# The first RMSNorm of a two-layer streaming encoder: sums of squares per token on ScalarE, evictions of x by two engines, small vectors from ScalarE's queue

**Trace summary.** How to read it: one execution, slowest core, us unless ns; L and a number is a source line. 1 busy time by engine, 2 the same in 40 slices (tenths; PEclk the granted TensorE clock), 3 DMA queues, 4 the chain that set the end, 5 groups by cost and what they waited for, 6 DMA issues and landing times.

```text
span 1541.6 us, 26228 instructions
## 1 busy us (share of the span) xinstructions
PE 1487.1 (96%) x10223; PEld 1445.8 (94%) x10223; DVE 980.2 (64%) x1754; ACT 566.4 (37%) x989; POOL 185.2 (12%) x196
## 2 busy tenths in 40 slices
PE   5999999999999999999998989999999999999997
PEld 5999889899999999999998967799999999999997
DVE  6345676548666666766677478626866666666656
ACT  4141475434323232333334157524433323232323
POOL 5002130120000000000023000021100000000000
PEclk9999999999999999999999989999999999999999
DMA  6422222532221221122204410021222222222102
GB/s 211 128 83 82 86 86 86 193 110 83 82 79 58 82 82 53 56 82 82 82 1 116 120 50 1 8 88 55 83 82 82 82 82 82 68 68 82 54 1 93
DMA packets 103638, 122.59 MB, mean 80 GB/s; under 512 B 12211, under 2 KB 96121, under 8 KB 103305
## 3 DMA queue, kind: packets, MB, share of 16 engines
q1 hardware_dynamic: 103576, 121.76, 24.4%
HBM read 109.89 MB, written 11.95 MB: 79 GB/s over the span
## 4 chain that ended last, share of the span: by engine, by line
PE 92%; DVE 6%; ACT 1%; issue 1%; DMA 0%; SPq 0%; DVEq 0%; ACTq 0%
PE ps L362 54%; PE ps L541 18%; PE ps L387 5%; PE ps L1791 3%; PE ps L1022 2%; DVE x_lo L451 2%; PE ps L1007 1%; PE ps L373 1%; PE ps L1300 1%; PE ps L987 1%; PE ps L1823 1%; DVE w_lo L349 1%; PE ps L1836 1%; DVE seq_states L2032 1%; DVE x_res L505 0%
## 5 line engine op out<-in xcount | busy, mean ns | idle before, releaser
L362 PE MATMUL ps<-x_hi,w_hi 128*128 128x320 f32 x1904 | 436.4, 310 | 12.4 <-DVE x_lo L451 6.9
L362 PE MATMUL ps<-x_lo,w_hi 128*128 128x320 f32 x1904 | 435.0, 310 | 0.0
L362 PE MATMUL ps<-x_hi,w_lo 128*128 128x320 f32 x1904 | 434.5, 309 | 0.0
L362 PEld LDWEIGHTS ps<-x_hi,w_hi 128*128 128x128 f32 x1904 | 318.9, 188 | 14.6 <-DVE w_lo L349 5.3
L362 PEld LDWEIGHTS ps<-x_lo,w_hi 128*128 128x128 f32 x1904 | 319.4, 188 | 0.0
L362 PEld LDWEIGHTS ps<-x_hi,w_lo 128*128 128x128 f32 x1904 | 319.3, 188 | 0.0
L342 ACT ACTIVATE w_hi<-w_raw 128x1024 fp32r<-128x1024 f32 x139 | 146.5, 1060 | 442.2 <-PE ps L362 393.1
L505 DVE TENSOR_TENSOR x_res<-x_res,ps 128x640 f32<-128x640 f32 x184 | 147.1, 817 | 121.0 <-PE ps L362 64.2
L349 DVE TENSOR_TENSOR w_lo<-w_raw,w_hi 128x1024 fp32r<-128x1024 f32 x139 | 172.4, 1245 | 29.6 <-ACT w_hi L342 22.2
L822 POOL TENSOR_TENSOR tail_cols<-up_rows,ones 128x4 f32 (+1 forms) x44 | 51.2, 1164 | 827.7 <-DVE up_rows L627 773.4
L625 DVE TENSOR_TENSOR up_rows<-ps,rstd_cols 128x320 f32<-128x320 f32 x88 | 43.1, 489 | 164.7 <-PE ps L362 164.7
(11 more groups left out here) (243 smaller groups left out, 1971.7 us busy)
## 6 DMA issues: line engine op xcount, KB each, us to landing
w_raw<-in_ffn_w_up_dram SPq DMA_DIRECT2D x44, 1024.0 KB, 5.2
d_raw<-in_ffn_w_down_dram SPq DMA_DIRECT2D x22, 1024.0 KB, 5.0
w_raw<-in_gla_w_in_dram SPq DMA_DIRECT2D x12, 1024.0 KB, 5.3
seq_states<-in_state_gla_dram SPq DMA_DIRECT2D x4, 1024.0 KB, 5.8
out_dram<-seq_states SPq DMA_DIRECT2D x4, 1024.0 KB, 6.7
w_raw<-in_gla_w_out_dram SPq DMA_DIRECT2D x4, 1024.0 KB, 7.4
w_raw<-in_att_w_q_dram SPq DMA_DIRECT2D x4, 1024.0 KB, 5.9
w_raw<-in_att_w_o_dram SPq DMA_DIRECT2D x4, 1024.0 KB, 5.2
```

The source lines that it names most:

```text
L362: mm = pe.matmul(PS[:, 2 * (u0 % 4) + f, 0:HALF], w[:, n0 % 4, k, :], x[:, k, f * HALF:(f + 1) * HALF], start=(k == 0 and a == 0), stop=(k ...
```

**Timings so far.**

| what | before |
|---|---|
| device time, median of 3 runs | 1542.2 us (1541.94 to 1542.3) |
| the profiled execution, its own time | 1543.35 us |
| its span in the trace | 1541.6 us |
| TensorE matmul busy | 1487.1 us (96%) |
| VectorE / ScalarE / GpSimd busy | 980.2 / 566.4 / 185.2 us |
| mean granted TensorE clock | 0.987 |
| last tile of x issued, landed after | 4.30 us, 6.4 us |
| last small vector issued, landed after | 5.04 us, 5.89 us |
| the first transpose of x starts | 11.32 us |
| 128x1024 fp32 `w_lo`, mean of all 139 | 1.245 us |
| first eviction of x, 128x512 / 128x128 | 0.69 / 0.28 us |

**Computes.**

```python
def rmsnorm(x, g):
    xf = x.astype(jnp.float32)
    y = xf * lax.rsqrt(jnp.mean(xf * xf, -1, keepdims=True) + EPS)
    return (y * g.astype(jnp.float32)).astype(x.dtype)

def gla_mixer(h, s0, w_in, w_g2, b_g2, g_onorm, w_out):
    p = h @ w_in
    q, k, v, r, gl = jnp.split(p, [QK_W, 2 * QK_W, 2 * QK_W + V_W, 2 * QK_W + 2 * V_W], axis=-1)
    log_a = jax.nn.log_sigmoid((gl @ w_g2 + b_g2).astype(f32)) / GLA_TAU
    ...

def trunk(x, ...):
    for layer in range(DEPTH):
        h = rmsnorm(x, norm_mix[layer])
        ...
        x = x + y
```

**Change tried.**

- The tiles of x are issued back to back on SyncE's queue, each with its own semaphore. The six small vector loads move to ScalarE's queue.
- ScalarE squares each 128-token tile of `x_in` as it lands and sums it along the free axis (`accum_out`) into one column of `SSF`. The eight squares of `x_res` on ScalarE and the clear and eight additions on GpSimd go away. VectorE then writes five diagonal blocks, the identity times a column of `SSF`, into `sum_sq`; the matmuls with ones are unchanged.
- The eviction of each step is shared: VectorE copies tokens 0 to 511, ScalarE tokens 512 to 639, with a new counter `x_end`.
- The first weight tile is split one step earlier in each engine's order.

```diff
         def front_sp(sp):
...
+            for t in range(TT):
+                sp.dma_start(XIN[:, t, :], xp[:, t, :] if t < TT - 1 else xs).then_inc(s_xin[t], 16)
...
             sp.wait_ge(free, U_X + KT)
+            sp.wait_ge(x_end, KT)
             sp.dma_start(XSP, X[:, :, :]).then_inc(s_spill, 16)
...
         def front_pool(pool):
...
-            clear_sums(pool, 0)
-            for k in range(KT):
-                add_squares(pool, k, 0)
-
...
         def front_pe(pe):
...
-            pe.wait_ge(s_xin, 16 * TT)
+            for t in range(TT):
+                pe.wait_ge(s_xin[t], 16)
             for k in range(KT):
                 u = U_X + k
                 if u >= 4:
                     pe.wait_ge(free, u - 3)
+                if k >= 4:
+                    pe.wait_ge(x_end, k - 3)
...
+            pe.wait_ge(x_end, KT - 3)
             fm_tile(pe, T_GL, U_GL, fresh=0)
+            pe.wait_ge(x_end, KT)
             stat_cols(pe, U_GL + 1, 0)
...
         def front_dve(v):
...
-                v.tensor_copy(X[:, k, 0:512], PS[:, 2 * (u % 4), :])
-                v.tensor_copy(X[:, k, 512:T], PS[:, 2 * (u % 4) + 1, 0:T - 512]).then_inc(free, 1)
+                v.tensor_copy(X[:, k, 0:512], PS[:, 2 * (u % 4), :]).then_inc(free, 1)
                 if k:
                     rest_x(v, k - 1, V_MIX, 0)
-                if k == 4:
+                if k == 3:
                     rest_tile(v, T_GL, inc=2)
             rest_x(v, KT - 1, V_MIX, 0)
+            v.wait_ge(s_setup, 6)
+            v.wait_ge(row_sq, TT)
+            for t in range(TT):
+                mm = v.tensor_scalar(SS[:, 128 * t:128 * t + 128], ident[:, :], SSF[:, t:t + 1], None, ALU.mult)
+            mm.then_inc(ss_done, KT + 1)
             rest_tile(v, 2)
             rest_tile(v, 3)
...
         def front_act(act):
...
+            for r, v in vecs:
+                act.dma_start(NRAW[r:r + v.shape[0], :], v).then_inc(s_const, 16)
+
+            def end_of_x(k):
+                u = U_X + k
+                act.wait_ge(full, u + 1)
+                act.activation(X[:, k, 512:T], PS[:, 2 * (u % 4) + 1, 0:T - 512], ACT.Copy).then_inc(x_end, 1)
+
+            squares = SQ[:, :, :].rearrange("p a t -> p (a t)")[:, 0:D]
+            for t in range(TT):
+                act.wait_ge(s_xin[t], 16)
+                if t:
+                    act.wait_ge(row_sq, t)
+                act.activation(squares, XIN[:, t, :], ACT.Square, accum_out=SSF[:, t:t + 1]).then_inc(row_sq, 1)
+            act.wait_ge(row_sq, TT)
+            end_of_x(0)
             for k in range(KT):
+                if k < KT - 1:
+                    end_of_x(k + 1)
                 act.wait_ge(free, U_X + k + 1)
+                act.wait_ge(x_end, k + 1)
                 round_x(act, k, V_MIX)
-                square_x(act, k, 0)
-                if k == 2:
+                if k == 1:
                     round_tile(act, T_GL, inc=2)
```

More of the change, by code:

```diff
@@ L200, in build @@
         s_const = sem("s_const")
-        s_xin = sem("s_xin")
+        s_xin = [sem(f"s_xin{t}") for t in range(TT)]
+        x_end = sem("x_end")
+        row_sq = sem("row_sq")
         s_raw = [sem("s_raw0"), sem("s_raw1")]
@@ L454, in square_x @@
         def square_x(act, k, norm, k2=None, i=0):
-            n = KT * norm + k
+            n = KT * (norm - 1) + k
             if n >= 2:
@@ L491, in clear_sums @@
         def clear_sums(pool, norm):
-            if norm:
-                pool.wait_ge(full, STATS_READ[norm])
+            pool.wait_ge(full, STATS_READ[norm])
             pool.memset(SS[:, :], 0.0).then_inc(ss_done, 1)
@@ L497, in add_squares @@
             n = (KT + 1) * norm + k
-            pool.wait_ge(sq_done, KT * norm + k + 1 + 4 * i)
+            pool.wait_ge(sq_done, KT * (norm - 1) + k + 1 + 4 * i)
             pool.wait_ge(ss_done, n + 1 + 4 * i)
@@ L1637, in front_dve @@
             v.wait_ge(xh_done, KT)
-            v.wait_ge(sq_done, KT)
+            v.wait_ge(row_sq, TT)
             v.memset(M16[:, :], 1.0).then_inc(dve, 1)
@@ L1721, in front_act @@
         def front_act(act):
+            vecs = ((0, A["norm_mix"].rearrange("l (k p) -> (l k) p", p=128)),
+                    (16, A["norm_ffn"].rearrange("l (k p) -> (l k) p", p=128)),
+                    (32, A["norm_kv"].rearrange("(k p) -> k p", p=128)),
+                    (40, A["norm_final"].rearrange("(k p) -> k p", p=128)),
+                    (48, A["gla_g_onorm"][0].rearrange("(k p) -> k p", p=128)),
+                    (50, A["gla_b_g2"][0].rearrange("(k p) -> k p", p=128)))
+            for r, v in vecs:
[12 more added lines that the diff above has]
+            end_of_x(0)
             for k in range(KT):
+                if k < KT - 1:
+                    end_of_x(k + 1)
                 act.wait_ge(free, U_X + k + 1)
+                act.wait_ge(x_end, k + 1)
                 round_x(act, k, V_MIX)
-                square_x(act, k, 0)
-                if k == 2:
+                if k == 1:
                     round_tile(act, T_GL, inc=2)
```

**Forecast.** TensorE's wait in the first 36 us, for VectorE slowed by GpSimd, was taken as the limit; 4.1 us from VectorE, 0.8 from earlier x and the clock gave 8, or 5 if it fell; 7 taken: 1535.3 us, range 1532.5 to 1539.

**After the run.** About level: a run takes 0.44% less time than it did.

| | before | changed |
|---|---|---|
| device time, median of 5 runs | 1542.2 us | 1535.98 us (1532.98 to 1536.93) |
| ratio to before, 95% interval | | 0.9956 (0.9942 to 0.9971) |
| span of the profiled execution (its own time) | 1541.6 us (1543.35) | 1534.9 us (1536.92) |
| GpSimd / VectorE busy | 185.2 / 980.2 us | 168.3 / 974.1 us |
| mean granted clock | 0.987 | 0.988 |

The change saves 6.2 us, 0.44%. In a second session on one chip the same pair gave 0.9966 (0.9955 to 0.9977). Ratios leave disturbed executions out; medians of the later runs are over all executions.

The account below looks back on a forecast made before the run.

Parts of the forecast that it names:

- VectorE slowed by its neighbour: Before the first weight tile, GpSimd's squares beside VectorE stretch x_lo from 0.88 to 1.35 us and w_lo to 2.48.
- The step on the clock: In the gate tile: gap under 2 us, full clock, next weight tile near 28, gain 8 us; 5 if the clock falls.
- From first eviction to gate tile: VectorE's copies, three x_lo, one w_lo and some waits for ScalarE take about 7.3 us instead of 11.4, giving 4.1.
- x lands sooner: At the start, without vector loads between them, the x tiles land about 0.8 us sooner.
- What lies behind gives nothing back: After the first weight tile, spill and weight loads move ahead as much as TensorE, so nothing takes the gain back.
- The slower way: Early weights share DMA with x, x lands 4 us later, clock falls, second weight pair late: about 1545 us; slower 0.02.

**Why the prediction was right.**

It held: 1535.98 us against a forecast of 1535.3 (1532.5 to 1539), faster. (A gain of 7 us from 1542.2 is 1535.2; the 0.1 does not matter.) The mechanism, VectorE slowed by its neighbour, was right. The step on the clock missed, and the allowance made for it covered it; two smaller terms were off and cancelled, which was luck.

**Main cause.** GpSimd's eight additions slowed the VectorE work that TensorE was waiting for: x_lo and w_lo, the rests of x and of a weight tile, stand before the first weight tile (the gate tile, 48 matmuls). The profile before has x_lo at 1.35 us and the first w_lo at 2.55; with the additions gone they take 0.87 and 1.22. With the new sums of squares alone, and loads, evictions and order as before, the time is 1539.3 us against 1543.5 for the kernel before on the same chip, and the stretch from first eviction to gate tile shrinks from 11.46 to 8.69 us. With useless additions put back into the changed kernel, x_lo took 1.27 and w_lo 2.27 us, and the second weight tile started 2.36 us later again. So most of the gain does not come from work saved on VectorE or ScalarE. It comes from taking work off an engine that nobody waited for: GpSimd's last addition ended at 33.11 us, and the matmuls that read the sum started at 34.19, right behind the gate tile. By the second weight tile's start, 3.69 of 6.14 us belong to the sums, or 3.94 with the 0.25 us by which that run's vectors happened to land late. Of these, 2.77 are the shorter stretch before the tile and 1.18 the tile itself, in which the clock was low for less long.

The additions slow the two operations that read two SBUF operands and leave the eviction, which reads PSUM, at 0.68 us. The Trainium skill says so in "SBUF — State Buffer", section "Who interferes with whom": a VectorE instruction with two SBUF inputs contends with a GpSimd instruction that reads SBUF, one with at most one such input (outside the two-port modes) does not. The traces agree in both halves: x_lo went from 0.87 to 1.27 us with the additions put back, and the eviction stayed at 0.68.

**From first eviction to gate tile: 7.3 us forecast, 7.79 measured.** The forecast added up VectorE's operations up to the end of w_lo. They had the durations forecast (0.87, 1.22) and ended at 18.39 us, 6.94 after the first eviction; what the sum left out was a wait. The tile started only at 19.24: it writes to unit 9 (counted from 0) of a ring of four and so needs the counter `free` at 6, and that is the eviction of the fifth step of x, which now comes behind w_lo instead of ahead of it. Moving the tile one step ahead spared an x_lo in front of it but not that copy. Shared evictions and the step together gave 0.90 us.

**x lands sooner: 0.8 us forecast, 1.31 measured at the first eviction.** x itself landed 0.79 us sooner (9.91 for 10.70), as forecast. But what had landed last before was a small vector, at 10.93, and that wait went too. The rest is the vectors' own transpose, which now ran at 7.65 us, in the wait for x, and no longer stands between landing and first transpose. This error of 0.5 us and the one before it cancelled by luck, so the gate tile's start was forecast at 19.2 and came at 19.24.

**The clock: the step that failed.** "The new gap is under 2 us, so I expect full clock" and "the next weight tile starts near 28". There were two gaps, 0.61 and 2.07 us, and in both profiles of the changed kernel the clock fell to 0.50 about a microsecond into the tile and stayed there for 3.4 us. That stretch cost 1.5 us: the tile took 8.80 us against 7.27 with 13 transposes put into the gaps, and the second weight tile started at 30.13 instead of 28.46. Still the fall was half as long as before, which gave 1.17 us. Nor would x_lo have bound the tile at full clock, as the forecast had it: in those 7.27 us TensorE was busy throughout. The forecast had 8 us with full clock and 5 with the old fall, and took 7; 6.2 were measured. Why the clock fell stays open in part: with the 13 transposes it stayed at 1.00 in two profiles of two, but it did so too in the one profile with the small vectors back on SyncE's queue, where the wait before the tile was 2.04 us and the one of 0.61 us was absent.

**What lies behind gives nothing back: held.** The starts are 6.14 us apart at the second weight tile and 6.15 at the log gate. The diagonal blocks, 1.07 us of VectorE, cost nothing: they ended at 25.9 us, and the matmuls with ones started at 28.05, right behind the gate tile.

**The slower way did not come.** The forecast had named one: weights issued early share the DMA engines with x, and x lands some 4 us later. The weights were issued from 3.36 us on, and x still landed at 9.91, 0.79 us sooner than before.

**What to carry to other kernels.**

Ask of a slow operation on the critical engine what runs beside it: the same instruction with two durations in one trace points to the neighbour, and moving the neighbour's work can be worth more than shortening the operation. When a tile is moved ahead in every engine's order, look up which buffer its first write needs and who frees it, or the copy left behind becomes the wait. A forecast that leans on the clock should carry both levels as two sums: here the tile at full clock and with the fall were 1.5 us apart in a gain of 6.

**What the runs showed of the hardware.**

In the changed kernel the granted clock was at 1.00 through both of TensorE's waits and fell only when the gate tile was already running: at about 20.5 us, in a tile started at 19.24, and at about 19.8 us in a second profile of the same kernel, in one started at 19.01. TensorE had no pause in the tile, and with 13 transposes put in ahead of it the clock stayed at 1.00 inside it (twice of two), so the stretch that pays need not be the one that brings the fall. In the kernel before, the clock had fallen near the end of a 5 us idle time and stayed low for 6.8 us. In the kernel with the new sums alone it fell at 21.6 us, at the end of a wait of 2.75 us.

GpSimd's additions are slowed in return. In the kernel before, the first five, beside VectorE, kept GpSimd busy for 9.77 us, 1.95 each, and the next two took 1.56. The useless ones put into the changed kernel took 1.81 on average for the first four, while VectorE ran x_lo and w_lo with only evictions between them, and 1.36 for the other four.
